# Order of the first weight loads, and a share of the first norm for VectorE, in an eight-core diffusion backbone

## What was changed

Two things. GpSimd waits, ahead of the first `lgx` tile, until the last token block of x has landed, and since it asks for tiles in order, everything behind that tile waits too. And in the first norm VectorE itself applies scale and shift to the pieces with odd `c`, right behind its product, while ScalarE skips them; a second semaphore counts these pieces, and ScalarE counts each of its own as two.

```diff
@@ rec (TensorE)
                 w.wait_ge(s_h, (8 * l + tb + 1) * 8)
+                if l == 0:
+                    w.wait_ge(s_hd, 4 * tb + 4)
@@ norm_apply (ScalarE)
+                if r == 0 and c % 2:
+                    return
                 w.wait_ge(s_tmp, i + 1)
...
                     act.activation(out=h[:, c, tb * TB:(tb + 1) * TB], in_=tmps[i % 3], func=AF.Identity,
                                    bias=mod[:, l, a + c:a + c + 1],
-                                   scale=mod[:, l, a + 8 + c:a + 9 + c]).then_inc(s_h, 1)
+                                   scale=mod[:, l, a + 8 + c:a + 9 + c]).then_inc(s_h, 1 if r else 2)
@@ norm_product (VectorE)
-                    if i >= 3:
-                        w.wait_ge(s_h, i - 2)
+                    if 3 <= i < 35 and i % 2 == 0:
+                        w.wait_ge(s_hd, (i - 2) // 2)
+                    elif i >= 3:
+                        w.wait_ge(s_h, i - 2 if i >= 35 else i - 1)
...
                 dve.tensor_tensor(out=tmps[i % 3], in0=xs(c, tb), in1=rstd[v % 2], op=ALU.mult).then_inc(s_tmp, 1)
+                if r == 0 and c % 2:
+                    w.wait_ge(s_mod, 2)
+                    w.wait_ge(s_tmp, i + 1)
+                    dve.tensor_scalar(out=h[:, c, tb * TB:(tb + 1) * TB], in0=tmps[i % 3], scalar1=mod[:, 0, 8 + c:9 + c],
+                                      scalar2=mod[:, 0, c:c + 1], op0=ALU.mult, op1=ALU.add).then_inc(s_hd, 1)
@@ load_tile (GpSimd)
+                if kind == 'lgx' and l == 0 and k == 0:
+                    w.wait_ge(s_ldx[NTB - 1], 16 * NCH)
                 if kind == 'ff1' and l % 3 == 0 and k == 1:
                     w.wait_ge(s_imm, 80 * (l // 3) + 80)
```

More of the change, by code:

```diff
@@ L275, in build_program @@
         s_sq, s_stat, s_rstd = sem('sq'), sem('stat'), sem('rstd')
-        s_tmp, s_h = sem('tmp'), sem('h')
+        s_tmp, s_h, s_hd = sem('tmp'), sem('h'), sem('hd')
         s_f1, s_relu, s_hid, s_f2, s_fres = sem('f1'), sem('relu'), sem('hid'), sem('f2'), sem('fres')
```

## What the kernel has to compute

```python
def _rmsnorm(x, g=None):
    y = x * lax.rsqrt(jnp.mean(x * x, axis=-1, keepdims=True) + EPS)
    ...
def _adaln(cond, w, b):
    m = jax.nn.silu(cond) @ w + b                  # (.., 6 * 1024)
    return [t[:, None, :] for t in jnp.split(m, 6, axis=-1)]
def _modulate(x, shift, scale):
    return _rmsnorm(x) * (1 + scale) + shift
def _lru_mixer(h, w_in, conv_w, conv_b, w_a, b_a, w_x, b_x, lam, w_out, h0):
    gate_br, rec = jnp.split(h @ w_in, 2, axis=-1)
    xf = _dwconv_centred(rec, conv_w, conv_b)
    # two directions: sigmoid gates from xf @ w_a and xf @ w_x, then a linear scan
    ...
    y = (hs_f + hs_b) * jax.nn.gelu(gate_br, approximate=True)
    return y @ w_out, final
def _trunk(x, cond, ...):
    for i in range(DEPTH):
        sh1, sc1, g1, sh2, sc2, g2 = _adaln(cond, P['w_mod'][i], P['b_mod'][i])
        h = _modulate(x, sh1, sc1)
        x = x + g1 * mixer(h)
        x = x + g2 * _sq_relu_mlp(_modulate(x, sh2, sc2), P['w_ff1'][i], P['w_ff2'][i])
    return _rmsnorm(x, P['final_g']), ...
```

## The kernel as it stood

| | |
|---|---|
| time, median of 3 runs | 3582.59 us |
| the three runs | 3558.86, 3582.59, 3635.73 us |
| time of the profiled execution | 3563.8 us |
| its span on the slowest core (core 1) | 3562.3 us |
| spans of the 8 cores | 3544.1 to 3562.3 us |
| PE busy | 3169.2 us, 89% of the span |
| DVE busy | 1929.7 us, 54% |
| ACT busy | 1647.7 us, 46% |
| POOL busy | 191.3 us, 5% |

### One profiled run, no edit

One profiled execution on the slowest core, in us unless ns is written; L12 is line 12 of the kernel. 1 busy time (PEld: TensorE's weight loads), 2 busy tenths in 40 slices (PEclk: granted clock), 3 DMA queues, 4 the chain that ended last, 5 costly groups with the idle time before them and its releaser, 6 DMA issues.

```text
span 3562.3 us, 47420 instructions; the slowest of 8 cores (3544.1 to 3562.3 us)
## 1 busy us (share of the span) xinstructions
PE 3169.2 (89%) x16352; PEld 1420.4 (40%) x16352; DVE 1929.7 (54%) x2623; ACT 1647.7 (46%) x2133; POOL 191.3 (5%) x248
## 2 busy tenths in 40 slices
PE   1686899999997989999899998999998886899998
PEld 0232344444444434444333333444443332344443
DVE  1698744444664743444666665544445898544445
ACT  3799641113633632114777775511225997512215
POOL 1010000000000000000011100000000000000000
PEclk8898899999997999999999998999999777999999
DMA  9261546553353344644454542364636213413222
GB/s 191 37 83 24 119 61 82 73 70 48 52 96 65 45 57 66 83 65 57 62 85 77 88 80 42 48 83 60 88 49 113 24 20 66 95 24 48 37 36 95
DMA packets 239945, 239.70 MB, mean 67 GB/s; under 512 B 42848, under 2 KB 195552, under 8 KB 239712
## 3 DMA queue, kind: packets, MB, share of 16 engines
q0 software_dynamic: 171840, 163.07, 35.7%
q1 hardware_dynamic: 67872, 73.59, 8.0%
HBM read 352.88 MB, written 33.69 MB: 109 GB/s over the span
## 4 chain that ended last, share of the span: by engine, by line
PE 73%; ACT 12%; issue 6%; DVE 4%; DMA 3%; SPq 1%; ACTq 0%; DVEq 0%; POOL 0%; POOLq 0%
PE ps L857 24%; PE ps L837 22%; PE ps L758 3%; PE ps L780 3%; PE ps L604 3%; PE ps L523 3%; PE ps L554 2%; PE ps L528 2%; PE ps L686 2%; PE ps L817 1%; DVE scr L1271 1%; ACT scr L1170 1%; PE ps L714 1%; DMA wr<-w_mod 1%; ACT xT L996 1%
## 5 line engine op out<-in xcount | busy, mean ns | idle before, releaser
L837 PE MATMUL ps<-h,wr 128*128 128x512 bf16 x4096 | 899.6, 379 | 39.3 <-ACT scr L1188 38.8
L857 PE MATMUL ps<-scr,wr 128*128 128x512 bf16 x4096 | 907.8, 379 | 0.0
L1188 ACT ACTIVATE scr<-ps 128x512 f32<-128x512 f32 x512 | 304.5, 596 | 1198.8 <-PE ps L837 1193.8
L1581 DVE TENSOR_TENSOR scr<-scr 128x512 bf16<-128x512 f32 x512 | 353.9, 692 | 564.9 <-ACT scr L1188 564.9
L1591 DVE SCALAR_TENSOR_TENSOR xT<-ps,mod,xT 128x512 f32<-128x512 f32 x512 | 384.1, 750 | 457.6 <-PE ps L857 457.5
L837 PEld LDWEIGHTS ps<-h,wr 128*128 128x128 bf16 x4096 | 396.7, 98 | 529.5 <-issue 60.9
L857 PEld LDWEIGHTS ps<-scr,wr 128*128 128x128 bf16 x4096 | 399.2, 98 | 479.2
L922 ACT ACTIVATE scr<-xT 128x512 bf16<-128x512 f32 x288 | 178.8, 624 | 243.5 <-DVE xT L1591 87.7
L1170 ACT ACTIVATE scr<-ps 128x1024 bf16<-128x1024 f32 (+3 forms) x256 | 218.6, 855 | 119.2 <-DVE ps L1549 67.3
L1549 DVE TENSOR_TENSOR ps<-ps,scr 128x128 f32<-128x128 f32 (+1 forms) x448 | 197.4, 493 | 131.9 <-PE ps L758 130.5
L947 ACT ACTIVATE h<-scr,mod 128x512 bf16<-128x512 f32 x256 | 203.8, 811 | 103.4 <-DVE scr L1271 103.2
(11 more groups left out here) (124 smaller groups left out, 2819.8 us busy)
## 6 DMA issues: line engine op xcount, KB each, us to landing
wr<-w_ff POOLq DMA_DIRECT2D x64, 1024.0 KB, 12.2
wr<-w_mod POOLq DMA_DIRECT2D x40, 1024.0 KB, 11.9
xT<-xin SPq DMA_DIRECT2D x48, 256.0 KB, 12.4
scr<-w_mod POOLq DMA_DIRECT2D x8, 1024.0 KB, 16.6
scr<-fbias POOLq DMA_DIRECT2D x16, 512.0 KB, 6.7
k_out<-wr SPq DMA_DIRECT2D x32, 256.0 KB, 3.4
v_out<-wr SPq DMA_DIRECT2D x32, 256.0 KB, 3.5
xd<-xT SPq DMA_DIRECT2D x32, 256.0 KB, 4.6
```

The lines of the kernel that those rows point to most:

```text
L837: mm = pe.matmul(ps[:, (v - 1) % 3, :], w1[:, k, (c % 4) * 128:(c % 4 + 1) * 128], h[:, k, tb * TB:(tb + 1) * TB], start=(k == 0), stop=(k ...
L857: mm = pe.matmul(ps[:, 3 + (v - 1) % 3, :], w2[:, k % 4, oc * 128:(oc + 1) * 128], hid[:, k, tb * TB:(tb + 1) * TB], start=(k == 0), stop= ...
L1188: act.activation(out=rl[(v - 1) % 2], in_=ps[:, (v - 1) % 3, :], func=AF.Relu).then_inc(s_relu, 1)
L1581: dve.tensor_tensor(out=hid[:, c, tb * TB:(tb + 1) * TB], in0=r, in1=r, op=ALU.mult).then_inc(s_hid, 1)
```

## On the chip

The edit hardly moved the run time (-0.46%).

| | before | with the change |
|---|---|---|
| median of 22 runs each | 3609.16 us | 3553.9 us |
| lowest run | 3558.24 us | 3539.82 us |
| ratio of the runs compared | | 0.9954, 95% interval 0.9936 to 0.9971 |
| time of the profiled execution | 3563.8 us | 3547.33 us |
| its span, slowest core | 3562.3 us (core 1) | 3545.8 us (core 5) |

The change makes the kernel 0.46% faster, some 16 us (10 to 23 us by the interval). The two medians are 55 us apart only because they also hold executions in which one die ran at a lower clock; the ratio leaves those out.

A forecast was written before the change was run, and what follows sets the result against it. The prediction took the wait for x, then ScalarE, to bound the first 111 us. Gains of 8 to 9 and 2 us, about 10 to 11, gave 3553 us from 3563.8; it forecast 3560 us, range 3538 to 3595.

The forecast's parts named there:

- ScalarE's wait for x and then ScalarE itself bound the stage: First 111 us: ScalarE lacks token block 2 of x for 10.6 us, then limits from 73.2 us with squares and applies.
- x lands 8 to 9 us sooner once the weights are out of its way: Loading of x: token block 2 lands some 4 us behind its last request instead of 12.7, all on the path.
- the delayed weights come in time: Held weight tiles: the moved 4 MB load from about 72 to 105 us, before the gate products at 135.6 us.
- the shared apply is worth 2 us: First norm: eight pairs gain 0.45 us each, 3.6 us; the last 12 applies cost 1 to 2 us; together 2 us.
- The loss over the last twelve pieces: End of the first norm, where ScalarE no longer squares: VectorE's pace costs about 1 to 2 us more.
- The forecast's sum of 10 to 11 us: Whole kernel: x landing sooner plus the shared apply, carried on unchanged, from 3563.8 to about 3553 us.
- the forecast of 3560 us: Whole kernel: set above the 3553 us sum because repeats before lay higher; within 2% of before at 0.97.

## Review

### Why the time fell, and why the forecast was too small

The kernel got 0.46% faster (ratio 0.9954, interval 0.9936 to 0.9971, some 16 us), because in the first 110 us, while TensorE has little to do, the last piece of h is written 13.5 us sooner (109.4 to 95.9 us, mean of 8 cores). 7.5 us of it are x landing sooner behind a late request for the weights, 6.0 us are the norm shared between ScalarE and VectorE. Behind this stage the gain is carried on: the first gate product starts 14.0 us sooner and the mean span of the cores is 12.0 us shorter.

**That ScalarE's wait for x and then ScalarE itself bound the stage** was right. With the late request alone ScalarE's first square of token block 2 of x came at 62.9 us instead of 71.6, and the stretch from there to the last piece of h stayed at 37.5 us (37.8 before). With the shared apply alone this stretch fell to 33.7 us.

**That x lands 8 to 9 us sooner once the weights are out of its way** was near in size: 9.6 us between the slowest cores of the two profiles, 7.5 us as the mean of the 8. It was composed otherwise. The forecast had the last piece of the block land about 4 us behind its request instead of 12.7; on the slowest core it landed 9.6 us behind it, which is 3.1 us of gain. The other 6.5 us came from the request itself, at 53.8 instead of 60.4 us: the requests began 0.9 us sooner, and the eight pieces of the block were asked for within 4.3 us instead of 9.9. The forecast had left the requests where they were. Why a request is issued faster with less traffic was not tried. The Trainium skill, "DMA: Bandwidth & Descriptors", section "Queues, rings and completion order", says that each DMA engine takes the queues that have work in turn, packet by packet. By that rule x and the weights, which come over two queues, share every engine, and the trace agrees: block 2 lands sooner when one queue is held.

**That the delayed weights come in time** was right. They were asked for 28.5 us later (77.1 instead of 48.6 us for the mod tiles), the queues were quiet soon after 100 us, and the first gate product started at 119.9 us, 24.0 us behind the last piece of h, much as before (24.5 us).

**That the shared apply is worth 2 us** is the step that failed; it was worth 6.0. The forecast gained 3.6 us over eight pairs of pieces, each with two squares, and gave 1 to 2 us back over the last twelve pieces, because VectorE, with two products and an apply for each pair, was put at 2.0 us a pair. ScalarE computes the reciprocal root three times in the stretch, which takes 2.35 us each in both kernels and cuts the rest into four parts (means of the 8 cores):

| part of the stretch | before | after | gain |
|---|---|---|---|
| the first 5 squares | 5.4 us | 4.0 us | 1.4 us |
| the next 8 squares | 10.1 us | 7.7 us | 2.4 us |
| the last 3 squares and the applies behind them | 7.2 us | 6.3 us | 0.9 us |
| the last 8 pieces of h, no squares | 8.0 us | 6.7 us | 1.3 us |

Three things were mis-sized:

- VectorE's pair takes 1.86 us and not 2.0: two products started 0.6 us apart and an apply of 0.555 us. By this pace eight pairs gain an estimated 8 x (2.45 - 1.86) = 4.7 us and not 3.6; the first three parts of the table measure 4.7 us.
- The loss over the last twelve pieces was put at 1 to 2 us, which does not follow from the forecast's own pace. ScalarE alone writes its last eight pieces in 5.75 us, 1.44 us a pair, so at 2.0 us a pair six pairs would lose 6 x 0.56 = 3.4 us, and next to nothing would be left of the 3.6. Measured, the last eight pieces take 6.7 us in the shared form, a loss of 1.0 us. The four pieces ahead of them lose nothing, as the third part shows, whose gain of 0.9 us is that of its three squares: VectorE alone writes the last piece of a block, while ScalarE goes on to the next reciprocal root.
- ScalarE's queue held more than squares and applies. Two convolution taps of 1.2 us each stand between its last eight applies. With these taps moved behind the last apply the stretch of the kernel before fell by 2.2 us (37.6 to 35.4, the wait for the last block of x taken off), while with the shared apply it stayed at 31.3 us. So 2.2 of the 6.0 us are taps that now hide behind VectorE. The forecast had counted only the norm's own squares and applies.

4.7 - 1.0 + 2.2 = 5.9 us, close to the 6.0 measured. The Trainium skill, "VectorE: DVE Perf Modes", says in its section "Mode 2×_2P — use both read ports for one tensor" that an fp32 tensor_scalar gets twice the pace while an fp32 tensor_tensor stays at one. The trace agrees in direction only: 555 ns for the apply with a bf16 output against 684 ns for the product of the same 128x512.

The forecast also took the two parts as a plain sum. They are not quite that. With the shared apply alone all 8 cores waited again, 2.4 us in the mean, for the last block of x, and the late request took that wait away: judged alone, the shared apply shortened the stretch by 4.0 us (37.8 to 33.7, or to 31.3 without the wait), beside the late request by 5.7 us (37.5 to 31.8). And with both parts the stretch is some 0.4 us longer than these 31.3 us of the shared apply alone with that wait taken off: some of VectorE's applies then take up to 1.0 us instead of 0.55, at the time when GpSimd issues the held requests.

The forecast's sum of 10 to 11 us was two thirds of the 16 us that the comparison shows; the lower end of the interval, 10 us, does not rule it out, but the last piece of h, written 13.5 us sooner, speaks against it. That the forecast of 3560 us lies near the measured median of 3553.9 us is luck. It was the sum taken off the profiled execution, 3553 us, with 7 us added because the repeats lay higher; taken off the median of the three runs before, 3582.59 us, the same sum gives 3572 us, and these three runs alone spread over 77 us.

### What to carry to other kernels

Before sharing an engine's work with another one, list everything in its queue over the stretch that is being shortened, not only the operation that is moved: what stands between may hide for free behind the new limit. Where a stage waits for an input that shares the DMA engines with weights wanted much later (here some 60 us later), hold the weights' requests until the input has landed, and check that they still land ahead of their first use. Such a gain ends where the engine that works on the input has no wait left: with the late request alone ScalarE still waited 0.9 us for x, with the shared apply beside it 3.5 us, 1.3 us of the difference because it was through with the blocks ahead sooner. Judge such parts by marks inside the stage: the whole times, with an interval of 0.2% to either side, could not tell 6 us from 2, the marks could. Compare marks of kernels that ran together where you can, as x landed 1.1 to 1.5 us sooner in the kernels of another session in which nothing of its loading was changed.

### What the hardware showed that was not expected

After the first norm the gain differs between the cores by up to 11 us, nearly as much as the change is worth. With the change, cores 4 and 5 wrote their last gate product at 364.3 us and the other six at 353.6 to 356.7 us, though all eight started them between 118.6 and 121.4 us. The stages of cores 3 and 4, same columns as above:

```profile
120.00:200.00 80.00, 59.02 (x351) 24.99 (x352) 64.68 (x42) 74.67 (x57) 8.07 (x10) 0.91 0.58 77
200.00:280.00 80.00, 64.56 (x383) 28.05 (x381) 75.66 (x50) 75.92 (x56) 5.43 (x7) 0.94 0.34 43
```

```profile
120.00:200.00 80.00, 64.49 (x342) 26.00 (x340) 62.17 (x41) 71.06 (x54) 8.08 (x10) 0.78 0.56 72
200.00:280.00 80.00, 69.08 (x351) 27.93 (x352) 71.95 (x49) 70.17 (x53) 5.43 (x7) 0.75 0.40 48
```

The granted clock of TensorE, as a share of full speed, was 0.78 and 0.75 on core 4 where core 3 had 0.91 and 0.94. Core 4 got fewer products done in these stages (342 and 351 against 351 and 383) and was busy longer with them. Core 5 had the same clock as core 4. In the profile of the kernel before no core showed this in these products, and core 1, the slowest, had its low stretch late (0.92 from 2800 us on, where core 1 with the change had 0.95). In all six profiles of this case the slowest core, which makes the metric, is one of the pair (0 and 1, 2 and 3, 4 and 5, 6 and 7) with the lowest mean granted clock: 0.946 for core 1 before and 0.948 for core 5 with the change, where most others had 0.955 to 0.959. Such a stretch is not all of it: with the change core 6, at 0.956, ended only 3.1 us ahead of core 5. What brings it on is open.
